# Moving tile 0's gathered rows in the head of a streaming-encoder step

## What was changed

The list of the order is made otherwise for the head. All first-table rows of tile 0 stand directly behind tile 1's norm and the first query entry, before any search of tile 1 (all of tile 1's query products are issued at that entry); 55% of tile 0's second-table rows stand beside tile 1's searches. Segment 1's mixes get the other 45% and 40% of tile 1's first-table rows in their first 0.28, the other 60% in the next 0.42, and 40% of tile 1's second-table rows in the last 0.30. Segment 2's first 0.47 gets the rest of these with tile 2's first-table rows. So that the second-table rows of tile 0 can begin earlier, its index list is transposed by itself, at its last search entry. Opening and closing of a tile's u and v work become entries of their own. From segment 3 on the halves are as before.

```diff
+def u_rows(g, lo=0.0, hi=1.0):
+
+    n = u_pieces(g)
+    out = [("u", g, (q, part)) for q in range(round(lo * n), round(hi * n)) for part in range(2)]
+    return [("u_open", g, None)] * (lo == 0) + out + [("u_close", g, None)] * (hi == 1)
...
-def spread(g, mixes):
...
+def spread(mixes, us, vs):
+
+    left_u, left_v, order = list(us), list(vs), []
+    n_u, n_v = len(us), len(vs)
...
+ROUNDS = {
+    1: [(0.28, u_rows(1, 0.0, 0.4), v_rows(0, 0.55, 1.0)), (0.42, u_rows(1, 0.4, 1.0), []), (0.30, [], v_rows(1, 0.0, 0.4))],
+    2: [(0.47, u_rows(2), v_rows(1, 0.4, 1.0)), (0.53, u_rows(3), v_rows(2))],
+    3: [(0.50, u_rows(4), v_rows(3)), (0.50, u_rows(5), v_rows(4))],
+    4: [(0.50, u_rows(6), v_rows(5)), (0.50, u_rows(7), v_rows(6))],
+}
...
-    order = [("mix", None, x[0]) for x in merged(SEGMENTS[0])]
-    for s in SEGMENTS[:-1]:
-        mixes = closed(s, 1) + merged(SEGMENTS[s.n + 1])
-        rounds = range(s.first_tile, s.first_tile + s.tiles)
...
+    order, rest = [("mix", None, x[0]) for x in merged(SEGMENTS[0])], closed(SEGMENTS[0], 1)
+    order += spread(rest[:2], u_rows(0), []) + spread(rest[2:], [], v_rows(0, 0.0, 0.55))
+    for s in SEGMENTS[1:]:
+        mixes = merged(s)
...
+        for part, us, vs in ROUNDS[s.n]:
+            end, upto = at, upto + 2.0 * part
...
+            order += spread(mixes[at:end], us, vs)
...
+                            if not ahead(s, j):
+                                yield "query"
+                        for c in range(2 * PH if ahead(s, j) else 0):
                             yield "query"
                         yield "keys"
...
+                        if g == 0:
+                            pe.wait_ge(S["idx_ready"], 1)
+                            pe.transpose(pm[:, 5, 0:s.rows], idx_f[0:s.rows, j, :], ident[0:s.rows, 0:s.rows]).then_inc(S["idx_turned"], 1)
+                            pe.wait_ge(S["idx_t_ready"], 1)
```

More of the change, by code:

```diff
@@ L192 @@
 STEPS = {"main": [x for s in SEGMENTS for x in main_steps(s)], "attn": [("attn", s, j) for s in SEGMENTS for j in range(NJ)]}
-FIRST_ROUND = 0.42
 BUDGET = {"embed": (0.065, 0.09), "pair": (0.67 / NJ, 0.54 / NJ), "project": (0.135, 0.055), "query": (0.085, 0.13), "topk": (0.045, 0.185)}
@@ L221, in cuts, with v_rows @@
     return [("ranks", 1, 1), ("first", 1, 2), ("second", 1, 2)]
-def spread(g, mixes):
[L226 to L229, removed]
+def u_rows(g, lo=0.0, hi=1.0):
+    n = u_pieces(g)
+    out = [("u", g, (q, part)) for q in range(round(lo * n), round(hi * n)) for part in range(2)]
+    return [("u_open", g, None)] * (lo == 0) + out + [("u_close", g, None)] * (hi == 1)
+def v_rows(g, lo=0.0, hi=1.0):
+    n = v_pieces(g)
+    out = [("v", g, (q, c)) for q in range(round(lo * n), round(hi * n)) for c in range(2)]
+    return [("v_open", g, None)] * (lo == 0) + out + [("v_close", g, None)] * (hi == 1)
+def spread(mixes, us, vs):
+    left_u, left_v, order = list(us), list(vs), []
+    n_u, n_v = len(us), len(vs)
     all_u, all_v = sum(x[1] for x in mixes), sum(x[2] for x in mixes)
     sum_u = sum_v = 0.0
+    while left_u and left_u[0][0] == "u_open" or left_v and left_v[0][0] == "v_open":
+        order.append((left_v if left_v and left_v[0][0] == "v_open" else left_u).pop(0))
     for name, free_u, free_v in mixes:
@@ L238, in spread @@
             if due_v:
-                order.append(("v", g - 1, left_v.pop(0)))
+                order.append(left_v.pop(0))
             if due_u:
-                order.append(("u", g, left_u.pop(0)))
+                order.append(left_u.pop(0))
             if not due_u and not due_v:
@@ L244, in spread, with alternate @@
     assert not left_u and not left_v
[L245 to L252, removed]
+    return order
+def alternate(us, vs):
+    opened, us = us[:1], us[1:]
+    started, vs = vs[:1], vs[1:]
+    out, n = started + opened, BESIDE if us else 0
     for i in range(n):
         out += vs[2 * i:2 * i + 2] + us[i * len(us) // n:(i + 1) * len(us) // n]
-    return [("open", g, None)] + out + vs[2 * n:] + [("close", g, None)]
+    return out + vs[2 * n:]
+ROUNDS = {
[4 more added lines that the diff above has]
+}
 def ring_homes():
@@ L272, in plan @@
 def plan():
-    order = [("mix", None, x[0]) for x in merged(SEGMENTS[0])]
-    for s in SEGMENTS[:-1]:
-        mixes = closed(s, 1) + merged(SEGMENTS[s.n + 1])
-        rounds = range(s.first_tile, s.first_tile + s.tiles)
[L280 to L284, removed]
+    order, rest = [("mix", None, x[0]) for x in merged(SEGMENTS[0])], closed(SEGMENTS[0], 1)
+    order += spread(rest[:2], u_rows(0), []) + spread(rest[2:], [], v_rows(0, 0.0, 0.55))
+    for s in SEGMENTS[1:]:
+        mixes = merged(s)
+        share, at, done, upto = [x[1] / sum(y[1] for y in mixes) + x[2] / sum(y[2] for y in mixes) for x in mixes], 0, 0.0, 0.0
+        for part, us, vs in ROUNDS[s.n]:
+            end, upto = at, upto + 2.0 * part
+            while end < len(mixes) and (upto > 1.99 or done < upto):
+                done += share[end]
                 end += 1
-            order += spread(g, mixes[at:end])
+            order += spread(mixes[at:end], us, vs)
             at = end
     for g in range(SEGMENTS[-1].first_tile, len(TILES) + 1):
-        order += alternate(g)
+        order += alternate(u_rows(g) if g < len(TILES) else [], v_rows(g - 1))
     return order
@@ L583, in columns, with ahead, left_to_turn @@
             return slice(s.passes[i][0] * P, s.passes[i][-1] * P + s.rows)
+        def ahead(s, j):
+            return s.n == 0 and j == 1
+        def left_to_turn(s):
+            return range(1 if s.n == 0 else 0, s.tiles)
         def sl(s, t):
@@ L785, in _ @@
             for kind, g, arg in order:
-                if kind == "open" and g < len(TILES):
-                    seg, t = TILES[g]
+                if kind == "u_open":
                     pool.wait_ge(S["idx_ready"], g + 1)
@@ L832, in extra @@
             def extra(kind, g):
-                if kind == "open" and g > 0:
-                    rows = TILES[g - 1][0].rows
-                    act.wait_ge(S["weight_turned"], g)
+                rows = TILES[g][0].rows
+                if kind == "v_open":
+                    act.wait_ge(S["weight_turned"], g + 1)
                     tl.link(act.activation(wgt_t[:, 0:rows], pacc[:, 0, 0:rows], ACT.Copy))
[L837 to L846, removed]
+                    spread_block(g, 0)
+                    spread_block(g, 1)
+                elif kind == "u_close":
+                    act.wait_ge(S["u_used"], u_before(g + 1) * PIECE)
+                    act.activation(dots[:, 0:u_slots(g)], dots[:, 0:u_slots(g)], ACT.Gelu).then_inc(S["gelu_done"], 1)
+                elif kind == "v_close":
+                    tl.next(S["mv2s"])
+                    act.activation(sd2[0:rows, :], mv2[0:rows, 1:2], ACT.Sqrt, bias=eps_ln[0:rows, :]).then_inc(S["sd2s"], 1)
             def turned(s, t):
-                act.wait_ge(S["idx_turned"], s.first_tile + s.tiles)
+                act.wait_ge(S["idx_turned"], 1 if s.n == 0 and t == 0 else s.first_tile + s.tiles)
                 if s.n >= 2:
@@ L884, in mixing @@
                         else:
-                            for t in range(SEGMENTS[s.n - 1].tiles):
+                            for t in left_to_turn(SEGMENTS[s.n - 1]):
                                 turned(SEGMENTS[s.n - 1], t)
@@ L1050, in mixing @@
                         g = s.first_tile + j
+                        if g == 0:
+                            turned(s, j)
                         if s.sample:
@@ L1115, in extra @@
             def extra(kind, g):
[L1116 to L1121, removed]
+                if kind == "v_open":
+                    rows = TILES[g][0].rows
+                    if g > 0:
+                        pe.wait_ge(S["f_read"], g)
+                    pe.wait_ge(S["weight_ready"], g + 1)
+                    if folds(g) == 1:
                         x = pe.transpose(pacc[:, 0, 0:rows], wgt[0:rows, :], ident[0:rows, 0:rows])
@@ L1124, in extra @@
                         for h in halves():
-                            x = pe.matmul(pacc[h, 0, 0:rows], wgt[h, 0:u_slots(g - 1)], ident[h, h], start=True, stop=True, skip_group_check=True)
+                            x = pe.matmul(pacc[h, 0, 0:rows], wgt[h, 0:u_slots(g)], ident[h, h], start=True, stop=True, skip_group_check=True)
                     x.then_inc(S["weight_turned"], 1)
@@ L1144, in mixing @@
                             old = SEGMENTS[s.n - 1]
-                            for t in range(old.tiles):
+                            for t in left_to_turn(old):
                                 pe.wait_ge(S["idx_ready"], old.first_tile + t + 1)
                                 x = pe.transpose(pm[:, 5, t * P:t * P + old.rows], idx_f[0:old.rows, t, :], ident[0:old.rows, 0:old.rows])
-                            x.then_inc(S["idx_turned"], old.tiles)
+                            x.then_inc(S["idx_turned"], len(left_to_turn(old)))
```

(18 more changed lines are left out.)

## The computation

```python
h = _layer_norm(ALPHA * h + m, ln1_g[l], ln1_b[l])
f = _peer(h, peer_wq[l], peer_subkeys[l], peer_u[l], peer_v[l])
...
q = (xb @ wq).reshape(PEER_BLOCK, PEER_HEADS, 2, PEER_HALF).astype(f32)
s = jnp.einsum('thcd,hcnd->thcn', q, subkeys.astype(f32))
s1, i1 = lax.top_k(s[:, :, 0], PEER_TOPK)
s2, i2 = lax.top_k(s[:, :, 1], PEER_TOPK)
...
top, sel = lax.top_k(cand, PEER_TOPK)
idx = jnp.take_along_axis(cidx, sel, axis=-1)
gate = jax.nn.softmax(top, axis=-1)
u = jnp.take(u_tab, idx, axis=0).astype(f32)
act = jax.nn.gelu(jnp.einsum('thed,td->the', u, xb.astype(f32)), approximate=False)
vv = jnp.take(v_tab, idx, axis=0).astype(f32)
return jnp.einsum('the,thed->td', gate * act, vv).astype(xb.dtype)
```

## Where the time went without the edit

| | before |
|---|---|
| median of three runs, us | 3831.88 |
| lowest to highest, us | 3828.97 to 3833.05 |
| profiled execution: its own time, us | 3839.45 |
| profiled execution: span, us | 3837.6 |
| PE, DVE, POOL busy, share of the span | 73%, 63%, 62% |
| moved, MB; mean GB/s | 1325.36; 345 |
| share of 16 DMA engines' span: gathers, direct transfers | 77.1%, 12.2% |
| mean granted TensorE clock, share of full speed | 0.852 |

### One profiled run, no edit

How to read it: one execution, slowest core, us unless ns; L and a number is a source line. 1 busy time by engine, 2 the same in 40 slices (tenths; PEclk the granted TensorE clock), 3 DMA queues, 4 the chain that set the end, 5 groups by cost and what they waited for, 6 DMA issues and landing times.

```text
span 3837.6 us, 48966 instructions
## 1 busy us (share of the span) xinstructions
PE 2795.9 (73%) x18591; PEld 1516.6 (40%) x18591; DVE 2425.1 (63%) x5633; ACT 669.6 (17%) x1913; POOL 2379.6 (62%) x2194
## 2 busy tenths in 40 slices
PE   7988447787947888768569887767566657576677
PEld 5667435555603444446124444543122222231111
DVE  3435889776895676767956667669745566673411
ACT  3341122331101222201022222100111111000000
POOL 0000356777456777775676777765767777767775
PEclk9988768899978998889788998888888877778799
DMA  3214679999989999999899999998999999999998
GB/s 121 73 40 169 246 273 319 350 393 394 362 307 380 400 397 395 369 393 367 327 393 389 400 392 369 359 389 321 371 398 409 410 397 410 404 368 403 408 409 341
DMA packets 371523, 1325.36 MB, mean 345 GB/s; under 512 B 40188, under 2 KB 75416, under 8 KB 360152
## 3 DMA queue, kind: packets, MB, share of 16 engines
q0 software_dynamic: 314576, 1145.45, 77.1%
q1 hardware_dynamic: 56712, 176.79, 12.2%
HBM read 1310.53 MB, written 11.29 MB: 344 GB/s over the span
## 4 chain that ended last, share of the span: by engine, by line
POOL 24%; DMA 16%; PE 12%; DVE 9%; issue 8%; ACT 1%; DVEq 0%; ACTq 0%; SPq 0%
POOL ring_v L752 12%; POOL ring_u L752 11%; DMA ring_v<-in_peer_v,idx_t 8%; DMA ring_u<-in_peer_u,idx 7%; PE pacc L1110 6%; PE pm L1071 3%; DVE ring_u L1460 2%; PE pm L1085 1%; DMA ring_u<-in_peer_v,idx_t 1%; DVE arena L1714 1%; DVE arena L1715 1%; DVE arena L1717 1%; DVE arena L1716 1%; PE pm L1302 1%; DVE arena L1713 1%
## 5 line engine op out<-in xcount | busy, mean ns | idle before, releaser
L752 POOL DMA_INDIRECT ring_u<-in_peer_u,idx x1088 | 1207.5, 1110 | 980.6 <-DVE gates L1703 395.7
L1460 DVE CUSTOM_DVE_ANT_0 ring_u<-ring_u,h 128x1024 f32<-128x1024 f32 x1088 | 1300.8, 1224 | 682.8 <-DMA ring_u<-in_peer_u,idx 652.2
L1110 PE MATMUL pacc<-ring_v,spread_w 128*32 128x512 f32 x4168 | 1082.9, 693 | 469.2 <-DMA ring_v<-in_peer_v,idx_t 460.4
L752 POOL DMA_INDIRECT ring_v<-in_peer_v,idx_t x1042 | 1121.5, 1076 | 438.6 <-issue 289.4
L1110 PEld LDWEIGHTS pacc<-ring_v,spread_w 128*32 128x32 f32 x4168 | 177.3, 117 | 1133.2 <-DMA ring_v<-in_peer_v,idx_t 947.4
L1071 PE MATMUL pm<-hT,wts 128*128 128x256 f32 (+2 forms) x2656 | 530.7, 359 | 21.3 <-DMA wts<-in_sets 13.8
L1071 PEld LDWEIGHTS pm<-hT,wts 128*128 128x128 f32 x2656 | 453.9, 204 | 133.9 <-issue 61.6
L1085 PE MATMUL pm<-arena 64*64 64x64 f32 (+1 forms) x6256 | 334.3, 244 | 112.3 <-DVE arena L1545 51.4
L1085 PEld LDWEIGHTS pm<-arena 64*64 64x64 f32 x6256 | 267.3, 145 | 245.9 <-issue 81.4
L1071 PE MATMUL pm<-wts,hT 128*128 128x384 f32 (+1 forms) x576 | 199.3, 501 | 7.0 <-DMA wts<-in_sets 7.0
L1071 PE MATMUL pm<-wts,mixT 128*128 128x128 f32 (+1 forms) x1152 | 147.9, 284 | 10.3 <-DVEq L541 5.1
(11 more groups left out here) (223 smaller groups left out, 2664.0 us busy)
## 6 DMA issues: line engine op xcount, KB each, us to landing
wts<-in_sets SPq DMA_DIRECT2D x82, 1536.0 KB, 9.3
ring_u<-in_peer_u,idx POOLq DMA_INDIRECT x1088
ring_v<-in_peer_v,idx_t POOLq DMA_INDIRECT x1042, 8.3
wts<-in_sets SPq DMA_DIRECT2D x11, 1024.0 KB, 17.2
arena<-in_subkeys SPq DMA_DIRECT2D x5, 1024.0 KB, 12.6
arena<-in_x_prompt SPq DMA_DIRECT2D x8, 512.0 KB, 9.8
out<-arena SPq DMA_DIRECT2D x64, 64.0 KB
out<-h POOLq DMA_DIRECT2D x8, 512.0 KB, 9.1
```

What stands on the lines that cost most here:

```text
L752: pool.indirect_dma_start(out=out, out_offset=None, in_=table, in_offset=bass.IndirectOffsetOnAxis(ap=index.bitcast(U32), axis=0)).then_in ...
L1110: x = pe.matmul(pacc[out, c, :], spread_w[:, blocks % 2, quad, place % EIGHTH, :], row[:, c * 512:(c + 1) * 512], start=(place == 0), stop ...
L1460: v.tensor_tensor_reduce(ring_u[:, row, :], ring_u[:, row, :], h1[:, g % 4, :], 1.0, 0.0, ALU.mult, ALU.add, dots[:, slot:slot + 1]).then_ ...
```

## Timing with the edit

Slower: a run takes 2.5% more time than it did.

The kernel became slower: 3926.47 us median (3920.65 to 3932.18) against 3832.47 before, a ratio of 1.025 with a 95% interval of 1.0232 to 1.0267. The prediction was 3793 us.

The account below looks back on a forecast made before the run. Transfers were taken to bound the kernel from 635 us on, not before. 72 us given back in segment 2 less 30 us lost in segment 1, about 40 us gained: 3793 us, range 3752 to 3848.

Parts of the forecast that it names:

- the dot products and transfers of tile 0: Head: 128 dot products, about 167 us, paced about equally by transfers and VectorE, ending near 600 us, 109 us earlier.
- would start 130 to 140 us later: Segment 1's mixing, put at about 550 us in the kernel before, starts 130 to 140 us later.
- the 690 that the sum goes on from: 70 second-table rows of tile 0 beside tile 1's searches take some 95 us, from near 600 to 690 us.
- all but 30 us: Segment 1, entered late, ends near 1170 us instead of 1140.
- the size of segment 1's chain: Segment 1: its own chain becomes the limit, put at 475 us; TensorE was 341 us busy of 410 before.
- the transfers would need only 400 us or so: Segment 1 carries 237 gathered rows in place of about 333, so its transfers need only 400 us or so.
- the 52 rows ahead: 51 second-table rows of tile 1, done before segment 2, save it 72 us at 379 GB/s; nearly all given back.
- nothing behind segment 2 would change: Behind segment 2: nothing changes, so the gain of about 40 us stays.
- The strongest way to the other side: Segment 1 doesn't shrink below 560 us, ends 100 us late; kernel 3860 us. Slower overall was given 0.21.

## Afterwards

### Why the prediction was wrong

The cause, outright. On each engine the instructions run in the order of the program's one list. The change puts all of tile 0's dot products on VectorE ahead of tile 1's searches, and 72 of its second-table sums on TensorE ahead of segment 1's mixing. Tile 1's index list comes 157 us later (652.8 for 496.4 us), and segment 1's embedding, which stands behind the sums on TensorE, begins 190 us later (694.1 for 503.9 us). From there to tile 3's index list, its end, segment 1 took 631 us before. With every gathered row taken away from beside it, it still took 498 us: at most 134 of the 190 us could be won back. With its 236 rows it took 568 us and won back 63. So tile 3's list comes 127 us later; 54 us of that are there without any row, and 73 come with the rows. Segment 2, with 52 rows fewer, gave 41 us back: 127 less 41 is the 86 us by which tile 5's list is late, and the rest of the program kept 80 of them.

What the rows beside segment 1 cost goes with tile 1's 128 dot products on VectorE: four kernels that had these beside it took 566 to 583 us from the embedding on, with anything from 56 to 184 second-table sums. That the dot products alone cost it was not tested.

The rows brought forward did fill the transfers early, but behind 860 us the order had too few left beside segment 1, and 402 us ran at 0.63 to 0.75 of the transfers' time. The same loss can be put as empty transfer time, since the same rows are done at tile 5's list. Before, up to tile 3's list and then segment 2:

```profile
395.00:1135.00 740.00, 522.75 (x3895) 343.66 (x3895) 599.88 (x1490) 147.73 (x411) 469.08 (x399) 0.84 0.89 333
1135.00:1925.00 790.00, 599.89 (x4164) 328.27 (x4164) 559.72 (x1271) 147.70 (x404) 553.75 (x500) 0.88 0.97 376
```

and after, up to tile 3's list (segment 2, from 1262 to 2011 us, had 0.95 in 749 us):

```profile
395.00:1262.00 867.00, 574.18 (x4104) 359.40 (x4104) 616.16 (x1504) 154.26 (x423) 484.94 (x452) 0.81 0.84 318
```

Up to tile 3's list the part not in use is 740 x 0.11 = 81 us before and 867 x 0.16 = 139 us after; in segment 2 it is 24 and 37 us. Together about 71 us more of it, of the 86. TensorE tells it as well: up to tile 3's list its idle time rises from 217 to 293 us, 76 us more, with one stall of 128.3 us in it that ends when VectorE, behind tile 0's last dot product, has formed tile 0's weights; the other 51 us are work, mostly the 52 sums taken ahead.

Point by point:

- That the dot products and transfers of tile 0 would pace each other and end near 600 us was right: 588.5 us.
- That segment 1, said to start its mixing about 550 us, would start 130 to 140 us later was short: its embedding began at 694.1 us, close to the 690 that the sum goes on from, but in the kernel before at 503.9. The prediction took the delay to be paid back, all but 30 us, within the segment.
- The step that failed is the size of segment 1's chain: "I put it at 475 us", from 690 us on, ending 30 us late. It took 572 us from 690 and ended 127 us late. With the rows taken away altogether the chain still needed 500 us from 690 (430 of mixing, 70 of searches): 25 us of the miss are the chain itself. The other 72 are the rows beside it, which the prediction put at nothing because the transfers would need only 400 us or so; the transfers did have room, and the rows lengthened the segment even so. The 475 us have no working: of the stretch of 410 us that is named for them, TensorE was idle for 69.
- That the 52 rows ahead would give back 72 us was the second mis-sized term: it was 41 us, and 29 us between the changed kernel and the one in which only these rows went back to segment 2. Segment 2 was taken to be transfer-bound at 0.97; relieved of rows, it shortened by 0.5 to 0.9 us a row in the kernels that took rows out of it, not 1.4.
- That nothing behind segment 2 would change was nearly right: of the 86 us 80 were left at the end.
- The strongest way to the other side was named rightly: a segment 1 that does not shrink below 560 us and ends 100 us late, at 3860 us, because dot products and searches still sit in its VectorE order. With 572 us and 127 us it came about and went further, and the comparison of the four kernels points at the dot products too.

The two halves of the change do not add up. With only the head in its old order the kernel took 3881 us, with only the 52 rows back in segment 2 it took 3969 us, with both changed 3926 us; the kernel before, with neither changed, took 3832 us. The same 52 rows went with 78 us more of segment 1 where its transfers were full and with none where they stood empty. So the rows ahead, which the prediction counts as a gain, lose 49 us beside the old head and win 43 beside the new one.

Of the loss of 94 us, 39 fit the second-table sums ahead of the mixing: dealt evenly over segment 1 instead, they left a kernel of 3887 us whose embedding began 37 us earlier. The even dealing itself was not tried apart from that. That the remaining 55 us are the dot products ahead of the searches is not shown, and two runs speak against reading it so: with the old head and the 52 rows ahead the kernel was as slow (3881 us), and with half of the dot products moved into segment 1 its embedding began 84 us earlier and it ended 17 us later, at 3909 us. There VectorE waited 81 us for first-table rows from 720 to 1040 us, for 28 in the kernel of 3887 us. An order in which tile 1's searches come first and tile 0's rows then follow was not tried.

The TensorE clock does not account for the length of segment 1, though it moves. The granted clock was 0.50 from 480 to 560 us, the 1.2 GHz level, while TensorE did nothing, and 0.93 from 653 to 860 us, once the sums had begun. The Trainium skill, page "TensorE: Matmul & The Clock Gate", section "What's actually happening", gives an idle array the lower of two rates. The trace agrees with 0.50. From tile 1's to tile 3's list, however, the mean was 0.87 in both kernels, and TensorE's work other than second-table sums took 363 us before (483 less 120) and 364 us after (482 less 118).

### What to carry to other kernels

A gap in a bandwidth-bound kernel's transfers can be filled by moving rows forward, but where the engine that consumes them follows the program's order, as VectorE and TensorE did here, everything behind them waits, also work that makes the next transfers possible. Follow the instants at which the next addresses are known, and not only the share of the transfers in the stretch that is filled. Before counting on a segment to shrink, measure its chain with the other work taken away: one run with no gathered rows beside segment 1 would have shown that it ends at least 54 us late, not 30. The Trainium skill, page "Perfetto Trace Analysis", section "Optimization Strategy", says that interleaving regimes with different limits may help. In this case it did: with the 52 rows taken ahead in both kernels, the head that spreads its rows thinly between the searches was better by 46 us (3881 for 3926 us) than the dense one.

### What was not expected of the hardware

Nothing in the prices: a dot product took 1224 and 1225 ns in the two kernels and a second-table matmul 693 ns in both. In the kernel after, a dot product took 1224 ns both where the transfers had a share of 1.01 (653 to 860 us) and of 0.63 (860 to 1200 us). New was only how unlike the marginal cost of rows was in one program: nothing to 15 us for 52 to 76 second-table rows beside a segment 1 with room in its transfers, 78 us for 52 of them where they were full, and 102 us for 64 first-table rows where they were full for a part of it.
